# Delta rule's powers in four quadrants of TensorE, its inverse added by an identity product, norm factors from 32 rows

### What does this kernel compute?

```python
N = -M                                   # strictly lower 64x64, one per head and chunk (4 x 8 = 32 of them)
T = jnp.eye(C) + N
P = N
for _ in range(GDN_CHUNK_LOG2 - 1):      # 5 times
    P = jnp.einsum('bhnij,bhnjk->bhnik', P, P)
    T = T + jnp.einsum('bhnij,bhnjk->bhnik', T, P)
w = einsum(T, kb * exp(gcum)); u = einsum(T, vc * bc)
...
o = o * rsqrt(mean(o * o)) * norm_w      # per head, then * silu(z)
```

### What does the change do?

The odd chunks of the powers and of the inverse lie alternately in their own and in the other partition half: the products of steps 1 to 4 (of steps 0 to 3 for the inverse) write chunk `c+1` to the opposite half and to the next bank, so that the four 64x64 products of a chunk pair use the four quadrants of the array. For the first four inverse steps a second product, with the identity as weights, accumulates the old inverse in the same bank, and VectorE only copies. Banks now hold even and odd chunks, so the copies gather and scatter 64-column pieces. The norm rows are spread from 32 rows each instead of 128.

```diff
--- before.py
+++ after.py
@@ -426,6 +426,12 @@
         def tokens_at(base, i, c):
             return proj[:, base + i + 2 * (c // 4), PAD + 128 * (c % 4):PAD + 128 * (c % 4) + 128]
         GDN_D = 128
+
+        def chunks(t, f):
+            return t[:, :, :].rearrange("p i (c f n) -> p f (i c) n", f=2, n=64)[:, f, :, :]
+
+        def woven_bank(b):
+            return ps[:, b, :].rearrange("p (c n) -> p c n", n=64)
 
         x1 = nc.dram_tensor("x1", (128, KT, S), F32, kind="Internal").ap()
         x_spill = nc.dram_tensor("x_spill", (128, KT, S), F32, kind="Internal").ap()
@@ -976,14 +982,23 @@
                     mm = pe.matmul(ps[:, 4, 16 * k:16 * k + 16], gdn_c[:, k, :], gate, start=True, stop=True)
                 mm.then_inc(sem("g_summed"), 1)
 
-            def packed(o, lhs, rhs):
-
-                for c in range(8):
-                    x = slice(64 * c, 64 * c + 64)
-                    for j in range(2):
-                        r = slice(64 * j, 64 * j + 64)
-                        mm = pe.matmul(o[r, x], lhs[r, x], rhs[r, x], start=True, stop=True)
-                return mm
+            def woven(b, i, c):
+                return ps[:, b + c % 2, 256 * i + 64 * (c // 2):256 * i + 64 * (c // 2) + 64]
+
+            def packed(b, lhs, rhs, cross, add=False):
+
+                for i in range(2):
+                    for c in range(0, 8, 2):
+                        for part in range(1 + add):
+                            for f in range(2):
+                                x = slice(64 * (c + f), 64 * (c + f) + 64)
+                                for j in range(2):
+                                    r = slice(64 * j, 64 * j + 64)
+                                    to = 64 * (j ^ f) if cross else 64 * j
+                                    mm = pe.matmul(woven(b, i, c + f)[to:to + 64, :], ident[r, r] if part else lhs[r, i, x],
+                                                   rhs[r, i, x], start=(part == 0), stop=(part == add))
+                                if (i, c, part) == (1, 6, add):
+                                    mm.then_inc(full[b + f], 1)
 
             def spread(o, v, i):
 
@@ -1047,21 +1062,21 @@
                     mm.then_inc(full[6 + i], 1)
                 for it in range(5):
                     yield from beat.until(97 + 4 * it)
-                    for i in range(2):
-                        pe.wait_ge(read[6 + i], C_PT + it - 1)
-                        pe.wait_ge(read[4 + i], F_P + 2 * it - 1)
-                        packed(ps[:, 4 + i, :], nt_pow[:, i, :], n_pow[:, i, :]).then_inc(full[4 + i], 1)
-                        if it < 4:
-                            packed(ps[:, 6 + i, :], n_pow[:, i, :], nt_pow[:, i, :]).then_inc(full[6 + i], 1)
+                    for f in range(2):
+                        pe.wait_ge(read[6 + f], C_PT + it - 1)
+                        pe.wait_ge(read[4 + f], F_P + 2 * it - 1)
+                    packed(4, nt_pow, n_pow, it > 0)
+                    if it < 4:
+                        packed(6, n_pow, nt_pow, it > 0)
                     if it == 4:
                         pe.wait_ge(sem("qkv_silu"), 12)
                         for half in range(2):
                             turn_blocks(6 + half, V_T, 0, half)
                     yield from beat.until(99 + 4 * it)
-                    for i in range(2):
-                        pe.wait_ge(sem("inv_ready"), i + 1)
-                        pe.wait_ge(read[4 + i], F_INV + 2 * it - 1)
-                        packed(ps[:, 4 + i, :], n_pow[:, i, :], inv_t[:, i, :]).then_inc(full[4 + i], 1)
+                    pe.wait_ge(sem("inv_ready"), 2)
+                    for f in range(2):
+                        pe.wait_ge(read[4 + f], F_INV + 2 * it - 1)
+                    packed(4, n_pow, inv_t, it < 4, it < 4)
                 for half in range(2):
                     pe.wait_ge(read[6 + half], C_V)
                     turn_blocks(6 + half, V_T, 1, half)
@@ -1216,7 +1231,8 @@
 
                 pe.wait_ge(sem("gdn_factor"), 1)
                 for h in range(4):
-                    pe.matmul(ps[:, 4 + h, :], ident[:, 32 * h:32 * h + 1].broadcast_to([128, 128]), conv_out[:, 4, :],
+                    r = slice(32 * h, 32 * h + 32)
+                    pe.matmul(ps[:, 4 + h, :], ident[r, 32 * h:32 * h + 1].broadcast_to([32, 128]), conv_out[r, 4, :],
                               start=True, stop=True).then_inc(sem("gdn_rows"), 1)
 
             for s in range(1, 4):
@@ -1796,13 +1812,14 @@
                     A(n_pow[:, i, :], ps[:, 6 + i, :], ACT.Copy).then_inc(read[6 + i], 1)
 
             def take_powers(it):
-                for i in range(2):
-                    act.wait_ge(full[4 + i], F_P + 2 * it)
+                for f in range(2):
+                    act.wait_ge(full[4 + f], F_P + 2 * it)
                     if it < 4:
-                        act.wait_ge(full[6 + i], C_PT + it)
-                    A(n_pow[:, i, :], ps[:, 4 + i, :], ACT.Copy).then_inc(read[4 + i], 1)
-                    if it < 4:
-                        A(nt_pow[:, i, :], ps[:, 6 + i, :], ACT.Copy).then_inc(read[6 + i], 1)
+                        act.wait_ge(full[6 + f], C_PT + it)
+                    A(chunks(n_pow, f), woven_bank(4 + f), ACT.Copy).then_inc(read[4 + f], 1)
+                if it < 4:
+                    for f in range(2):
+                        A(chunks(nt_pow, f), woven_bank(6 + f), ACT.Copy).then_inc(read[6 + f], 1)
 
             def take_w_and_u():
                 for i, (b0, use) in enumerate(((6, C_W), (4, F_W))):
@@ -2627,9 +2644,12 @@
                     V.tensor_tensor(attn_t[:, i, :], attn_t[:, i, :], ps[:, 4 + i, :], ALU.mult).then_inc(read[4 + i], 1)
 
             def add_power(it):
-                for i in range(2):
-                    dve.wait_ge(full[4 + i], F_INV + 2 * it)
-                    V.tensor_tensor(inv_t[:, i, :], inv_t[:, i, :], ps[:, 4 + i, :], ALU.add).then_inc(read[4 + i], 1)
+                for f in range(2):
+                    dve.wait_ge(full[4 + f], F_INV + 2 * it)
+                    if it < 4:
+                        V.tensor_copy(chunks(inv_t, f), woven_bank(4 + f)).then_inc(read[4 + f], 1)
+                    else:
+                        V.tensor_tensor(chunks(inv_t, f), chunks(inv_t, f), woven_bank(4 + f), ALU.add).then_inc(read[4 + f], 1)
 
             def take_v(i):
                 for half in range(2):
```

### Where does the old version spend its time?

One profiled execution on the slowest core, in us unless ns is written; L12 is line 12 of the kernel. 1 busy time (PEld: TensorE's weight loads), 2 busy tenths in 40 slices (PEclk: granted clock), 3 DMA queues, 4 the chain that ended last, 5 costly groups with the idle time before them and its releaser, 6 DMA issues.

```text
span 2768.3 us, 33790 instructions
## 1 busy us (share of the span) xinstructions
PE 2749.8 (99%) x14076; PEld 2260.0 (82%) x14076; DVE 1478.1 (53%) x1742; ACT 838.6 (30%) x905; POOL 212.8 (8%) x205
## 2 busy tenths in 40 slices
PE   9999999999999999999999999999999999999998
PEld 7778877887888888789788888888888888888888
DVE  7456567853546554534865454444445454545455
ACT  5335346533312333322422122121222121212214
POOL 4003100530000000010100000000000000000034
PEclk9999999999999999999999999999999999999999
DMA  6225312442222211322332222322222222223242
GB/s 224 84 84 215 113 62 76 172 152 92 98 92 91 77 64 45 122 91 107 137 107 92 105 93 92 107 92 94 105 92 98 101 91 103 95 92 107 92 153 91
DMA packets 45914, 290.52 MB, mean 105 GB/s; under 512 B 5680, under 2 KB 9904, under 8 KB 12224
## 3 DMA queue, kind: packets, MB, share of 16 engines
q1 hardware_dynamic: 40064, 260.48, 26.3%
q0 software_dynamic: 5552, 27.86, 2.8%
q10 hardware_dynamic: 144, 0.01, 0.0%
HBM read 268.41 MB, written 16.78 MB: 103 GB/s over the span
## 4 chain that ended last, share of the span: by engine, by line
PE 98%; DVE 1%; ACT 0%; DMA 0%; issue 0%; DVEq 0%; POOL 0%; SPq 0%; ACTq 0%; POOLq 0%
PE ps L1357 10%; PE ps L1358 10%; PE ps L1359 10%; PE ps L680 10%; PE ps L681 10%; PE ps L682 10%; PE ps L1375 5%; PE ps L1374 5%; PE ps L1373 5%; PE ps L1254 1%; PE ps L1253 1%; PE ps L1252 1%; PE ps L845 1%; PE ps L844 1%; PE ps L846 1%; PE ps L985 1%
## 5 line engine op out<-in xcount | busy, mean ns | idle before, releaser
L1454 ACT ACTIVATE w_hi<-raw 128x2048 fp32r<-128x2048 f32 x227 | 434.6, 1915 | 1156.5 <-PE ps L1359 468.3
L2042 DVE TENSOR_TENSOR w_lo<-raw,w_hi 128x2048 fp32r<-128x2048 f32 x228 | 528.2, 2316 | 460.4 <-ACT w_hi L1454 460.4
L1357 PE MATMUL ps<-h_hi,w_hi 128*128 128x512 f32 x1280 | 497.9, 389 | 0.0
L1358 PE MATMUL ps<-h_lo,w_hi 128*128 128x512 f32 x1280 | 497.9, 389 | 0.0
L1359 PE MATMUL ps<-h_hi,w_lo 128*128 128x512 f32 x1280 | 497.9, 389 | 0.0
L680 PE MATMUL ps<-h_hi,w_hi 128*128 128x512 f32 x1216 | 488.6, 402 | 4.4 <-DVE h_lo L2047 4.4
L682 PE MATMUL ps<-h_hi,w_lo 128*128 128x512 f32 x1216 | 474.3, 390 | 0.0
L681 PE MATMUL ps<-h_lo,w_hi 128*128 128x512 f32 x1216 | 474.1, 390 | 0.0
L1359 PEld LDWEIGHTS ps<-h_hi,w_lo 128*128 128x128 f32 x1280 | 240.2, 188 | 49.9
L1357 PEld LDWEIGHTS ps<-h_hi,w_hi 128*128 128x128 f32 x1280 | 240.2, 188 | 49.9
L1358 PEld LDWEIGHTS ps<-h_lo,w_hi 128*128 128x128 f32 x1280 | 240.2, 188 | 49.8
(11 more groups left out here) (451 smaller groups left out, 3024.1 us busy)
## 6 DMA issues: line engine op xcount, KB each, us to landing
raw<-weights SPq DMA_DIRECT2D x231, 1024.0 KB, 4.8
x_spill<-X POOLq DMA_DIRECT2D x8, 1024.0 KB, 8.0
x_res<-x_in SPq DMA_DIRECT2D x4, 1024.0 KB, 6.8
x<-X POOLq DMA_DIRECT2D x4, 1024.0 KB, 4.5
x_res<-x SPq DMA_DIRECT2D x4, 1024.0 KB, 6.8
X<-x_spill POOLq DMA_DIRECT2D x4, 1024.0 KB, 9.1
x_back<-x_spill POOLq DMA_DIRECT2D x4, 1024.0 KB, 9.0
out<-y_acc SPq DMA_DIRECT2D x16, 256.0 KB, 2.1
```

What stands on the lines that cost most here:

```text
L1357: pe.matmul(o, w_hi[:, s % 2, w], h_hi[:, t, :], start=(t == 0), stop=False)
L1358: pe.matmul(o, w_hi[:, s % 2, w], h_lo[:, t, :], start=False, stop=False)
L1454: A(w_hi[:, slot, :], raw[:, slot, :], ACT.Copy).then_inc(w_hi_ready, 1)
L2042: V.tensor_tensor(w_lo[:, slot, :], raw[:, slot, :], w_hi[:, slot, :].bitcast(F32), ALU.subtract).then_inc(w_ready, 1)
```

### How fast was the old version?

| What | Value |
|---|---|
| median of 3 runs | 2770.08 us (2769.78 to 2771.85) |
| profiled execution | 2770.18 us, span 2768.3 us |
| TensorE busy | 2749.8 us (99%), granted clock 0.999 |
| VectorE / ScalarE busy | 1478.1 us (53%) / 838.6 us (30%) |
| L985, powers and inverse | 896 records, weights 64 rows x 64 columns, moving 64x64 |
| L968, gate turns | 32 records, weights 16x64, moving 16x4 |
| L1095, w | 64 records, weights 64x128, moving 64x64 |
| L1121, state update | 48 + 8 records, weights 64x128, moving 64x128 |
| L1219, norm rows | 8 records, weights 128x128, moving 128x512 |
| L1212, norm sums | 8 records, weights 128x32, moving 128x512 |

### Faster or slower?

The kernel needs nearly the same time, 0.26% less.

The kernel became faster: 2763.39 us (2762.79 to 2764.4, 9 runs) against 2770.08 us (2769.62 to 2772.12, 9 runs) of the kernel before, ratio 0.9974 with a 95% interval of 0.9966 to 0.9983. That is 6.7 us less where 6.2 us more was forecast, and outside the range given. The span of the profiled execution is 2761.5 us against 2768.3; TensorE is still busy for 99% of it, at a granted clock of 0.999, with 256 more records than before (14332 against 14076).

What follows compares the result with a forecast made beforehand. TensorE, busy for 99% of the span, was taken to set the end. Power products 0, inverse +7.5 and norm rows -1.3 summed to +6.2 us: predicted 2776.3 us, range 2772.0 to 2780.0.

Steps and rivals of the forecast that it cites:

- The price of the norm rows: Norm rows of the output: spread from 32 rows each, they were to take about 1.2 us instead of 3.43.
- the next unit's low weights came late: After the norm rows: low weights behind VectorE's tile chain end near 1160.0, needed near 1159, so about 1.3 of 2.2 us stays.
- weight loads are serial over the quadrants: Small TensorE products: loads into quadrants follow one another, about 29 ns for 64 columns, so four quadrants bring power products nothing.
- the power products at 0: Power steps: the number of products stays and four quadrants bring nothing, so no time is gained or lost.
- the inverse at +7.5 us: Inverse: identity products double the records in four of five steps, 1.87 us more each, +7.5 us.
- the strongest way to the other side: Loads into different quadrants overlap: three power steps halve (-5.8), the last by 1 us, identity products free; near 2762 us; faster 0.12.
- the 58 ns of the products with 128 weight columns: Products on two row halves with 64 moving columns: 58 ns a record, read as the weight load, since streams overlap.
- weights and not streams set the pace in the gate turns: Gate turns: with only 4 moving columns still 1.03 us for 32 records, 32 ns each, so weight loads pace them.
- streams overlap, which the forecast had too: State update: 0.67 us for 8 records with 128 moving columns on two row halves, too quick for streams one after another.

### Why was the prediction wrong?

What was right. TensorE sets the end, and the change acts there. The price of the norm rows was right: spread from four groups of 32 rows they took 1.15 us instead of 3.43 (forecast 1.2), and because the next unit's low weights came late, only a part stayed (forecast 1.3 us): 1.2 us by the trace, where TensorE's weight loads wait 1.1 us. With the rows spread from 128 again the changed kernel took 2764.78 us instead of 2763.39, 1.4 us more. The path of that wait is longer than the forecast's, which had the low weights behind VectorE's norm tiles: VectorE's last norm tile releases ScalarE, ScalarE makes the high weights, and VectorE stood idle for 1.1 us until they were there. The identity products, which let TensorE add the old inverse, do double the records of four inverse steps.

The step that failed was the reading that weight loads are serial over the quadrants, about 29 ns for 64 columns, so that four quadrants bring nothing. It put the power products at 0 and the inverse at +7.5 us; measured were -5.9 and +0.2. The main cause of the 6.7 us gained is that four quadrants of TensorE work side by side in loads and streams alike: a power step of 128 records took 2.02 us instead of 3.88, 15.8 ns a record instead of 30.3, which gives 5.9 us over the four steps, and the 256 added records cost only 0.2 us net, because they run in the same four quadrants. This was shown by putting the products back into the two diagonal quadrants and leaving all else of the change: 2776.49 us, 13.1 us more than the changed kernel, with every step of 128 records at 3.88 us again. That number is also the forecast's sum (2776.3 us), and not by luck: with two quadrants the four inverse steps cost 4 x 1.87 = 7.5 us more and the norm rows give about 1.2 back. Each term was right for two quadrants, and the one assumption about four turned the sign. The forecast had named the other case, loads that overlap between quadrants, as the strongest way to the other side, near 2762 us, and had given faster a chance of 0.12. That case is what happened, except that it had the identity products free, and they are not.

The Trainium skill, in "TensorEngine Tiling (Array Packing)", section "Key Properties", says that tiles operate independently and that different tiles can do weight loads and matmuls in parallel. By that rule the four quadrants halve the steps, and the trace after agrees: 2.02 us for 3.88.

How the rows misled. The gate turns, with 4 moving columns, took 32 ns a record, and this was read as one load after another at about 29 ns. They used two tiles in turn. A single tile needs about twice that, and two tiles show half of it: a serial load of 29 ns and a load of 58 ns done in two tiles at once look alike when every group that is looked at uses two tiles. The same holds for the 58 ns of the products with 128 weight columns, also two tiles in turn. The trace before had two groups that tell the readings apart, and the forecast left them aside. In L976 every product takes the full array, 128 weight columns with 16 moving; in L1002 the products have 128 rows and 64 weight columns, on the two column halves in turn:

```profile
956.21 0.80 PE ps L976 x8
```

```profile
1001.34 2.02 PE ps L1002 x64
```

The first is 100 ns a record and the second 32. If a load's price went by its columns alone, one after another, the full array would need 58 ns. If it went by the quadrants that a tile covers, 29 ns each, the column halves would need 58. A load of about 60 ns for 64 columns and twice that for 128, done in every tile at once, comes near both.

Products of the identity, put ahead of the gate turns of the changed kernel as a probe, showed it directly. With the granted clock at 0.50, one quadrant took 110 ns a record; two took 53 in the same rows, in the same columns and on the diagonal; four took 27; with the clock at 1.00 four took 15. In the pairs of the same rows and of the same columns the pace was the same with 4 moving columns and with 64, and with 128 weight columns a tile needed twice the time. So the reading that weights and not streams set the pace in the gate turns was right, and its step to serial loads was wrong.

The Trainium skill, in "TensorE: Matmul & The Clock Gate", section "LDWEIGHTS (loading the stationary operand)", puts a load at the number of weight columns divided by 1.2, in ns, whatever the rows. An estimate from that page is 53 ns for 64 columns and 107 for 128. The probe's full-array products, 114 ns a record with 128 columns at full clock, come near it, as do 58 ns for two tiles of 128 columns, 116 for each. With the granted clock at 0.50 the trace shows twice the figure, 215 ns for the full array, and there the measurement decides.

One more row bears on tiles side by side: four groups of 32 weight columns overlapped in the norm sums, 0.99 us for 8 records of 512 moving columns. It shows that streams overlap, which the forecast had too; with streams this long it can't speak of loads.

The identity products are not free: without them, and so without the old inverse in those sums, the kernel took 2758.73 us. That is 4.7 us less than with them, and four inverse steps of 1.09 us instead of 2.02 to 2.18 make 3.9 of it. Four quadrants alone would save 4 x (2.01 - 1.09) = 3.7 us there, so the identity products eat all that they bring to the inverse. For the odd chunks they are needed in this layout, as the old inverse lies in the other partition half than the new product. For the even chunks it lies in the same half, and the diff gives them identity products all the same. An estimate says that leaving out those of the even chunks alone would save nothing: the two quadrants of the odd chunks would keep their number of records, and each quadrant's own records set the time. No run tried it.

### What carries over to other kernels?

To price small matmuls from a trace, divide by the number of tiles that the group uses in turn, and ask for the time of one tile: a pace seen on two tiles can't tell a serial resource from a per-tile one. If a group with hardly any moving columns is no quicker, it is bound by its weight loads, and more tiles in turn still help. Look for groups in the same trace that use one tile, or tiles of another shape: here two of them would have decided the question. After such a speedup look for the engines that feed the next weights: here 1.1 of 2.3 us went there. And take the price of a wait from the start of the next stage before and after, as the idle time alone (0.7 us here) leaves out the slower records behind it.

### What did the runs show of the hardware that was not expected?

The time of a float32 record of a small tile was the same with 4 and with 64 moving columns: 53 ns in both for two tiles in the same rows, with the granted clock at 0.50. Loads of tiles in the same rows overlap as well as those of the diagonal.

The granted clock fell although TensorE had no idle time: it was 1.00 ahead of the probe, averaged 0.78 over the first group (one quadrant, 4 moving columns) and stood at 0.50, the 1.2 GHz level, from 931 us on. It stayed there through the remaining groups with 4 moving columns and the one-quadrant, same-rows and same-columns groups with 64, and came back to 1.00, 2.4 GHz, during the diagonal group with 64. A busy TensorE is thus no guarantee of the clock, and a probe with tiny streams has to be read beside it. In the changed kernel, without the probe, the products of the powers and the inverse ran at 1.00.
